# An encoder block on one core: top-64 token search in two halves, latents projected and split in the neighbourhood branch

## The chip, the core and the metric

The kernel runs on one core of a Trainium2 chip. The metric is the device time of one execution in microseconds (us), as the median of several. PE is TensorE, DVE VectorE, ACT ScalarE, POOL GpSimd, SP SyncE, whose queue issues nearly all transfers.

## What is computed

One layer on 512 tokens of width 1024, in float32:

```python
n = rmsnorm(h, g_mix)
q_na, k_na, v_na, c_q, c_kv, k_rope, q_mem, gate_logits = split(n @ w_in)
y_na = neighbourhood_attention(q_na, k_na, v_na, na_rpb)      # 8 heads of 64
q = rmsnorm(c_q, q_norm) @ w_uq        # 384 -> 8 heads of 64 + 32 rotary
kv = rmsnorm(c_kv, kv_norm) @ w_ukv    # 256 -> 8 heads of 64 keys + 64 values
y_mla = attention(q, [k_nope, rotary(k_rope)], v)
y_mem = memory_attention(q_mem, mem)   # 4 heads of 128, 256 memory tokens
h = h + (gate0 * (y_na @ w_o_na) + gate1 * (y_mla @ w_o_mla) + gate2 * (y_mem @ w_o_mem)) @ w_out
aff = softmax(rmsnorm(h, g_ffn) @ w_router + b_router)        # 512 x 16
g, idx = top_k(aff.T, 64)              # each of 16 experts takes its 64 best tokens
y = (silu(xs @ w_gate) * (xs @ w_up)) @ w_down * g            # xs = the chosen rows
out = rmsnorm(h + scatter_add(y, idx), g_final)
```

## The kernel before

Products that need accuracy are made of three matmuls: each operand is split into a high part (type fp32r, written by ACT) and a low part (the rest, by DVE), and high x high, high x low and low x high are added up in one PSUM bank (`passes`, L1039). So every weight matrix is loaded raw by SP (`load_job`, one of two buffers of 1 MB), its high half is made by ACT (L804) and its low half by DVE (L1420), for normal jobs in four quarters.

`plan` (L96) writes out one list of steps, and each engine walks through it and does its part of each step. Attention goes in units: 32 of the neighbourhood branch (`na`, numbers 0 to 31), 8 of the memory branch (`mem`, 32 to 39) and 32 of the latent branch (`mla`, 40 to 71). A step "unit" u issues the scores of block u on PE, their maximum and the scaling of block u-1 on DVE and the exponential on ACT; the step "turn" transposes the probabilities of block u-1 and multiplies those of block u-4 by the values. `weave` (L126) spreads fillers, other PE work, evenly between unit and turn. A projection of 8 k-chunks is a filler in four parts of 6 matmuls (`pieces`). Where a job ends (`end`), the split of the job after next is queued, a quarter for each unit that follows; what is left of it is put right ahead of the first tile that uses it.

Phase 0 weaves 33 fillers into the 32 units of `na`: the rest of the values, the query latents (`cq`), the memory queries, the sum of squares of the query latents (`ssq`, L1237) and their normalisation on DVE (`norm`: four reciprocals of 128 columns, L1448, then a gain for each chunk, L1452). Into the 13 steps of `mem` (numbers 32 to 44, five of them to drain) it weaves 19: the key latents (`ckv`), their `ssq`, the rotary key (`kpe`) and the rotary part of the queries (`uqpe`). A rotation (`rotate`, L1455) is four dependent DVE operations. `("latent", a, b)` splits the normalised latents into high (ACT) and low (DVE, L1525). After the drain follow, with nothing beside them, the split of the key latents, four query tiles (`uq`), the split of the position parts (`pe_split`, L846 and L1530) and four key tiles (`uk`). Then the latent branch, the gates and output projections, and the routing.

The routing: the router logits are transposed and scaled, softmax over 16 experts gives `aff`, which PE transposes to 16 partitions x 512 tokens in a PSUM bank. The search (L1643) takes 8 rounds of the 8 largest (`max`), their indices (`max_index`) and their replacement by -1 (`match_replace`), each on all 512. Values and indices go back through PE, GpSimd gathers the chosen rows from HBM (L792, 128 rows for two experts), and the experts run in pairs. SP streams 16 x 12 MB of expert weights from the moment the merged branches are done (L669) on, in an order written out in `LOAD_ORDER`, each into a buffer that must be free: before the first expert runs, room is for experts 0 and 1 only; the last quarter of expert 1's first down chunk waits for the first gather (L723), the next load for the first expert's first matmuls (L692).

Of the kernel before, what the change touches and what calls it, by code (L numbers as in the profile page):

```python
# [95 lines left out]
def plan():  # L96
# [20 lines left out]
    def tile(kind, args, j=None):  # L117
        steps.append(("tile", kind, args, j, 0))
# [67 lines left out]
    behind = 4 * 4  # L186
    woven.insert(behind, [("tile", "ssq", ("q",), None, 0)])
# [5 lines left out]
    woven = []  # L193
    j = job("in", C_CKV, 256, KB)
    for i in range(2):
        woven += pieces("ckv", (i, i), j, KB, 2)
    woven[-1].append(("end", j))
    woven.insert(2, [("rope_load",)])
    j = job("kr", 0, P, KB)
    norms = [("norm", "kv", n) for n in range(NORM_PARTS + 2)]  # L200
    key = pieces("kpe", (), j, KB, 2)
    woven += [[("tile", "ssq", ("kv",), None, 0)], key[0] + norms[0:1], key[1] + norms[1:3], key[2] + norms[3:5],
              norms[5:6] + [("latent", 0, 3)] + key[3] + [("end", j)]]
# [6 lines left out]
    j_pe, j = j, job("uq", 0, NA_W, Q_RANK // P)  # L210
    j_kv = job("ukv", 0, 1024, KV_RANK // P)
    for g in range(4):
        tile("uq", (g,), j)
        if g == 1:
            steps.append(("end", j_pe))
    steps += [("end", j), ("pe_split",)]
    for g in range(4):
        tile("uk", (g,), j_kv)
# [29 lines left out]
    for n, st in enumerate(steps):  # L248
# [9 lines left out]
        if queued and (st[0] == "latent" or st[0] in ("tile", "part") and st[3] == queued[0][1]):  # L258
            ordered += queued
            queued = []  # L260
# [64 lines left out]
def build(nc, ins, out):  # L325
# [53 lines left out]
    with ExitStack() as ctx:  # L379
# [30 lines left out]
        cq_hi = at("cq_hi", [P, 3, S], 168 * K, F32R)  # L410
        cq_lo = at("cq_lo", [P, 3, S], 174 * K, F32R)
        ckv_hi = at("ckv_hi", [P, 2, S], 180 * K, F32R)
        ckv_lo = at("ckv_lo", [P, 2, S], 184 * K, F32R)
# [4 lines left out]
        kp_hi = [at(f"kp_hi{i}", [P, S], (156 + 2 * i) * K, F32R) for i in range(2)]  # L418
        kp_lo = [at(f"kp_lo{i}", [P, S], (160 + 2 * i) * K, F32R) for i in range(2)]
        qp_hi = [at(f"qp_hi{i}", [P, S], off * K, F32R) for i, off in enumerate((136, 164))]  # L420
        qp_lo = [at(f"qp_lo{i}", [P, S], off * K, F32R) for i, off in enumerate((138, 166))]
# [29 lines left out]
        aff_t = at("aff_t", [N_EXP, S], 198 * K)  # L451
        R = 176 * K
        aff = at("aff", [P, TB, N_EXP], R)
        top_v = at("top_v", [N_EXP, P], R + 256)
        top_i = at("top_i", [N_EXP, CAP], R + 768, U32)
# [121 lines left out]
        def probs_out(eng, u, which):  # L577
# [5 lines left out]
            if u == first and GROUPS[g][:2] == ("mla", 0):  # L583

                eng.wait_ge(acc_done, acc_at["vmla", TB - 1] + 1)
            elif u == first and g >= 2:

                eng.wait_ge(acc_done, y_acc[g - 2] + (2 if GROUPS[g - 2][0] == "mem" else 1))
# [208 lines left out]
        def _(act):  # L797
# [26 lines left out]
            for n, st in enumerate(steps):  # L824
# [12 lines left out]
                if st[0] == "latent":  # L837

                    act.wait_ge(latent_ready, 5 if st[2] == 5 else 3)

                    act.wait_ge(acc_done, n_phase[0] if st[2] == 5 else y_acc[4] + 2)
# [959 lines left out]
```

## Time and profile before

| | us |
|---|---|
| median of 3 runs | 1087.1 |
| lowest, highest | 1085.57, 1091.54 |
| the profiled execution | 1086.08 |
| its span, first to last instruction | 1084.3 |
| PE busy | 970.4 |
| DVE busy | 443.7 |
| ACT busy | 312.3 |

Busy times are sums over the whole span. A share of the span says little here, since the stages have different limits; the table is to be read with the windows by stage and with the chain of waits, which follows back from the last instruction what each piece of work waited for. The granted clock of PE has two levels, 1.2 and 2.4 GHz, shown as 0.50 and 1.00, and a mean between them is a mixture over time. A matmul's record overlaps that of the next, so its price is the distance of starts.

### The profile page before, as it was taken

The numbers are of one execution on the slowest core, as the hardware profiler recorded it, in microseconds if no ns is written. First come the engines' busy times: TensorE is split into PE (matmuls) and PEld (weight loads), VectorE is DVE, ScalarE is ACT, GpSimd is POOL, SyncE is SP. The second block draws the span as 40 slices with busy tenths as digits, with TensorE's granted clock in tenths as the row PEclk, the third lists the DMA queues.
The fourth block names the chain that finished last, engine by engine and source line by source line (L and its number), as shares of the span: only waits on it lengthen the run. The fifth ranks groups of instructions, "written<-read, shape, count | busy, mean of one in ns | idle before, by whom it ended". The sixth has DMA issues, their size and how long they took to land.

```text
span 1084.3 us, 12396 instructions
## 1 busy us (share of the span) xinstructions
PE 970.4 (89%) x4995; PEld 594.4 (55%) x4995; DVE 443.7 (41%) x757; ACT 312.3 (29%) x573; POOL 36.0 (3%) x30
## 2 busy tenths in 40 slices
PE   5899999987899999999999189999999989899885
PEld 4788776765677888888786033333333333333222
DVE  3621567676574233335431813232323232323224
ACT  4722556554564323233432100101101010000004
POOL 0180000000000000000000000000000000000000
PEclk9999999989999999999999689999999999989998
DMA  9423120212100452322387789999999999999993
GB/s 295 137 79 97 39 79 20 64 40 95 35 28 2 123 144 86 108 87 79 116 337 322 291 318 432 426 426 428 426 429 427 430 426 429 428 430 427 427 424 120
DMA packets 55896, 258.92 MB, mean 239 GB/s; under 512 B 4366, under 2 KB 33451, under 8 KB 43051
## 3 DMA queue, kind: packets, MB, share of 16 engines
q1 hardware_dynamic: 54410, 253.56, 59.2%
q0 software_dynamic: 1152, 4.19, 1.0%
q8 instruction: 32, 0.52, 0.2%
q10 hardware_dynamic: 288, 0.53, 0.2%
q14 instruction: 14, 0.11, 0.0%
HBM read 254.08 MB, written 4.19 MB: 238 GB/s over the span
## 4 chain that ended last, share of the span: by engine, by line
PE 68%; DMA 16%; DVE 8%; ACT 4%; issue 3%; SPq 1%; ACTq 0%; DVEq 0%; POOLq 0%
PE bank L1323 13%; DMA gu_w<-in_w_up 12%; PE bank L1044 10%; PE bank L1045 10%; PE bank L1046 10%; PE bank L1358 8%; DMA down_w<-in_w_down 2%; PE bank L1087 2%; PE bank L1121 2%; PE bank L1078 2%; PE bank L1302 2%; PE bank L1174 1%; PE bank L1175 1%; PE bank L1176 1%; DMA w_raw<-in_w_mem_kv 1%
## 5 line engine op out<-in xcount | busy, mean ns | idle before, releaser
L1323 PE MATMUL bank<-gu_w,xs_t 128*64 128x512 f32 x1024 | 236.1, 608 | 13.1 <-DMA gu_w<-in_w_gate 11.9
L1323 PEld LDWEIGHTS bank<-gu_w,xs_t 128*64 128x64 f32 x1024 | 71.4, 139 | 160.7 <-issue 138.4
L1420 DVE TENSOR_TENSOR w_lo<-w_raw,w_hi 128x2048 fp32r<-128x2048 f32 (+4 forms) x71 | 97.4, 1372 | 144.0 <-ACT w_hi L804 144.0
L1044 PE MATMUL bank<-nt_hi,w_hi 128*128 128x512 f32 x336 | 137.0, 408 | 3.6 <-DVE nt_lo L1580 1.9
L1046 PE MATMUL bank<-nt_hi,w_lo 128*128 128x512 f32 x336 | 132.3, 394 | 0.0
L1045 PE MATMUL bank<-nt_lo,w_hi 128*128 128x512 f32 x336 | 132.2, 394 | 0.0
L1358 PE MATMUL bank<-down_w,hidden_t 128*64 128x512 f32 x464 | 105.3, 604 | 7.8 <-ACT hidden_t L990 5.9
L1674 DVE TENSOR_TENSOR h_tok<-bank,h_tok 128x512 f32<-128x512 f32 x120 | 74.4, 683 | 25.7 <-PE bank L1302 25.7
L804 ACT ACTIVATE w_hi<-w_raw 128x2048 fp32r<-128x2048 f32 (+4 forms) x71 | 80.5, 1137 | 8.9 <-PE bank L1176 7.4
L1044 PEld LDWEIGHTS bank<-nt_hi,w_hi 128*128 128x128 f32 x336 | 63.8, 190 | 22.0 <-issue 8.6
L1046 PEld LDWEIGHTS bank<-nt_hi,w_lo 128*128 128x128 f32 x336 | 63.8, 190 | 13.6
L1358 PEld LDWEIGHTS bank<-down_w,hidden_t 128*64 128x64 f32 x464 | 32.7, 138 | 70.3 <-issue 61.5
L1045 PEld LDWEIGHTS bank<-nt_lo,w_hi 128*128 128x128 f32 x336 | 64.1, 191 | 12.6 <-issue 0.2
L1691 DVE SCALAR_TENSOR_TENSOR ye_lo<-bank,slot_gain,ye_hi 128x512 fp32r<-128x512 f32 x16 | 12.0, 751 | 133.0 <-ACT ye_hi L995 133.0
L1680 DVE TENSOR_TENSOR silu_s<-silu_s,bank 128x512 f32<-128x512 f32 x16 | 11.0, 688 | 115.0 <-ACT silu_s L988 115.0
L990 ACT ACTIVATE hidden_t<-bank 128x512 f32<-128x512 f32 x16 | 9.6, 597 | 166.0 <-PE bank L1338 166.0
L988 ACT ACTIVATE silu_s<-bank 128x512 f32<-128x512 f32 x16 | 9.6, 598 | 137.3 <-PE bank L1323 137.3
L995 ACT ACTIVATE ye_hi<-bank,slot_gain 128x512 fp32r<-128x512 f32 x16 | 11.0, 687 | 117.7 <-PE bank L1358 115.5
L1087 PE MATMUL bank<-ident,probs 128*128 128x128 f32 x240 | 38.0, 281 | 2.4 <-DVE probs L1491 2.0
L1087 PEld LDWEIGHTS bank<-ident,probs 128*128 128x128 f32 x240 | 28.7, 142 | 15.6 <-DVE probs L1491 7.3
L969 ACT ACTIVATE gate_s<-bank 128x512 f32<-128x512 f32 x24 | 14.4, 598 | 78.6 <-PE bank L1046 78.6
L1491 DVE TENSOR_SCALAR probs<-probs,soft_r 128x256 f32<-128x256 f32 (+2 forms) x80 | 32.9, 420 | 2.6
(259 smaller groups left out, 1358.1 us busy)
## 6 DMA issues: line engine op xcount, KB each, us to landing
gu_w<-in_w_up SPq DMA_DIRECT2D x32, 2048.0 KB, 29.6
gu_w<-in_w_gate SPq DMA_DIRECT2D x31, 2048.0 KB, 28.8
down_w<-in_w_down SPq DMA_DIRECT2D x29, 2048.0 KB, 21.8
w_raw<-in_w_in SPq DMA_DIRECT2D x22, 1024.0 KB, 5.0
w_raw<-in_w_mem_kv SPq DMA_DIRECT2D x4, 1024.0 KB, 9.5
w_raw<-in_w_out SPq DMA_DIRECT2D x4, 1024.0 KB, 5.0
last_down<-in_w_down_last SPq DMA_DIRECT2D x4, 1024.0 KB, 22.5
x_tok<-in_x SPq DMA_DIRECT2D x4, 512.0 KB, 11.6
```

What stands on the lines that cost most here:

```text
L804: act.activation(w_hi[j % 2][:, part], w_raw[j % 2][:, part], ACT.Copy).then_inc(w_hi_ready, end - q)
L1044: pe.matmul(ps, l_hi, r_hi, start=(k == 0), stop=False)
L1045: pe.matmul(ps, l_hi, r_lo, start=False, stop=False)
L1046: last = pe.matmul(ps, l_lo, r_hi, start=False, stop=(k == n_k - 1))
L1078: last = pe.matmul(SC[(u + hp) % 3][:], q[part, rows], k[part, :], start=(n == 0), stop=(n == 5))
L1087: last = pe.transpose(TR[u % 2][:, P * j:P * j + P], probs[u % 3][:, P * j:P * j + P], ident[:])
L1121: last = pe.matmul(ps[64 * hp:64 * hp + 64, cols], v[:, kt, c0:c0 + 64], buf[:, hp, j, cols], start=(j == 0), stop=(j == len(kts) - 1))
L1323: last = pe.matmul(bank[m][CAP * hf:CAP * hf + CAP, :], xs_t[:, 4 * c + k, rows], gu_w[i][2 * m + c][:, k, HALF * hf:HALF * hf + HALF], st ...
L1358: last = pe.matmul(bank[4][CAP * hf:CAP * hf + CAP, :], hidden_t[:, k, CAP * c:CAP * c + CAP], w[:, HALF * hf:HALF * hf + HALF], start=(c ...
L1420: dve.tensor_tensor(w_lo[j % 2][:, part], w_raw[j % 2][:, part], w_hi[j % 2][:, part].bitcast(F32), ALU.subtract).then_inc(w_lo_ready, end ...
L1491: last = dve.tensor_scalar(probs[u % 3][:, part], probs[u % 3][:, part], soft_r[:, u % 4, hp:hp + 1], None, ALU.mult)
L1674: dve.tensor_tensor(h_tok[:, t, cols], tok_banks(e, t)[hf][:], h_tok[:, t, cols], ALU.add).then_inc(summed, 1)
```

## The change

It has two parts that do not depend on each other.

The plan. The key latents are now projected, and their sum of squares taken, among the fillers of `na` (42 in place of 33), between the second and the third memory-query projection; the high and low parts of the query latents are made there too, one chunk to a step, and two of the four reciprocals of the key latents. Into the 13 steps of `mem` go now 13 fillers: `kpe` in four parts with the rest of the key latents' normalisation, two `uqpe` tiles, four `uq` tiles, the split of the position parts and three of four key tiles; only `uk` 1 stands alone behind them. To that end the split latents have buffers of their own (in the free space at 207 KB and over their raw values), and some waits fall or change.

The search. `aff` is laid out as 128 x 4 x 32 with zeros in the upper 16 of each 32, in the block order 0, 2, 1, 3, so that two transposes give 64 partitions x 256: partitions 0 to 15 hold the experts' first 256 tokens, 32 to 47 their last 256. The rounds run on both at once over 256 elements. Then the two sorted lists of 64 are merged: the larger of entry i of one and entry 63-i of the other, with its index.

```diff
-    for c in range(2):
-        j = job("in", C_QM + 256 * c, 256, KB)
+    for kind, c0, first in (("qmem", C_QM, 0), ("ckv", C_CKV, 0), ("qmem", C_QM + 256, 2)):
+        j = job("in", c0, 256, KB)
         for i in range(2):
-            woven += pieces("qmem", (2 * c + i, i), j, KB, 2)
+            woven += pieces(kind, (first + i, i), j, KB, 2)
+            if kind == "qmem" and i == 0:
+                woven.append([("tile", "ssq", ("kv" if first else "q",), None, 0)])
         woven[-1].append(("end", j))
...
-    for n, place in enumerate((17, 18, 19, 20, 25, 26, 27)):
+    for n, place in enumerate((17, 18, 19, 20, 22, 23, 24)):
         woven[place].append(("norm", "q", n))
+    for i, place in enumerate((26, 27, 28)):
+        woven[place].append(("latent", i, i + 1))
+    for n, place in enumerate((35, 37)):
+        woven[place].append(("norm", "kv", n))
     weave(0, range(na, mem), beside + woven)
...
+    woven = pieces("kpe", (), job("kr", 0, P, KB), KB, 2)
+    woven[0] += [("rope_load",), ("norm", "kv", 2)]
+    woven[1].append(("norm", "kv", 3))
+    woven[2].append(("norm", "kv", 4))
+    woven[3] += [("end", woven[3][0][3]), ("norm", "kv", 5)]
     j = job("uq", NA_W, 256, Q_RANK // P)
-    pe_parts = pieces("uqpe", (0, 0), j, 3, 1) + pieces("uqpe", (1, 1), j, 3, 1)
-    woven += pe_parts
+    woven += [[("tile", "uqpe", (0, 0), j, 0), ("latent", 3, 5)], [("tile", "uqpe", (1, 1), j, 0), ("end", j)]]
+    j = job("uq", 0, NA_W, Q_RANK // P)
+    woven += [[("tile", "uq", (g,), j, 0)] for g in range(4)]
+    woven[-1] += [("end", j), ("pe_split",)]
+    j_kv = job("ukv", 0, 1024, KV_RANK // P)
+    woven += [[("tile", "uk", (g,), j_kv, 0)] for g in (2, 3, 0)]
     weave(0, range(mem, mla + DRAIN), woven)
-    steps.append(("latent", 3, 5))
...
+    tile("uk", (1,), j_kv)
...
-            for t in range(TB):
-                last = pe.transpose(bank[2][0:N_EXP, P * t:P * t + P], aff[:, t, :], ident[:])
+            for b in range(2):
+                last = pe.transpose(bank[2][0:CAP, P * b:P * b + P], aff[:, 2 * b:2 * b + 2, :].rearrange("p a e -> p (a e)"), ident[:])
...
             for r in range(CAP // 8):
-                v8, i8 = top_v[:, 8 * r:8 * r + 8], top_i[:, 8 * r:8 * r + 8]
-                left = bank[2][0:N_EXP, :] if r == 0 else aff_t[:]
+                v8, i8 = half_v[:, 8 * r:8 * r + 8], half_i[:, 8 * r:8 * r + 8]
+                left = bank[2][0:CAP, 0:S // 2] if r == 0 else aff_t[:]
...
-            for r in range(2):
-                last = dve.tensor_copy(top_f[:, CAP * r:CAP * r + CAP], top_i[:])
-            last.then_inc(top_ready, 1)
-            dve.tensor_copy(top_v[:, CAP:2 * CAP], top_v[:, 0:CAP]).then_inc(top_ready, 1)
+            dve.tensor_copy(other_v[:], half_v[2 * N_EXP:3 * N_EXP, ::-1])
+            link(dve.tensor_copy(half_f[:], half_i[:]))
+            dve.tensor_tensor(kept[:], half_v[0:N_EXP, :], other_v[:], ALU.is_ge)
+            link(dve.tensor_scalar(other_f[:], half_f[2 * N_EXP:3 * N_EXP, ::-1], float(S // 2), None, ALU.add))
+            dve.tensor_tensor(top_v[:].rearrange(pairs, a=2), twice(half_v), twice(other_v), ALU.max).then_inc(top_ready, 1)
+            link(dve.tensor_tensor(half_f[0:N_EXP, :], half_f[0:N_EXP, :], other_f[:], ALU.subtract))
+            link(dve.tensor_tensor(half_f[0:N_EXP, :], half_f[0:N_EXP, :], kept[:], ALU.mult))
+            dve.tensor_tensor(top_f[:].rearrange(pairs, a=2), twice(half_f), twice(other_f), ALU.add).then_inc(top_ready, 1)
```

On DVE, at the end of the memory branch, this is the order before. `y_mem_lo` is a result of the memory branch, `cq_lo` the low query latents, rope the rotation:

```order
L1491 TENSOR_SCALAR probs_108<-probs_108,soft_r 128x256 x2
L1439 TENSOR_TENSOR y_mem_lo_119<-bank,y_mem_hi_118 128x512
L1439 TENSOR_TENSOR y_mem_lo_125<-bank,y_mem_hi_124 128x512
L1420 TENSOR_TENSOR w_lo_55<-w_raw_51,w_hi_53 128x192
L1448 RECIPROCAL rms_root<-rms_root 128x128
L1452 SCALAR_TENSOR_TENSOR c_kv<-c_kv,gain_t,rms_root 128x512
L1420 TENSOR_TENSOR w_lo_55<-w_raw_51,w_hi_53 128x192
L1452 SCALAR_TENSOR_TENSOR c_kv<-c_kv,gain_t,rms_root 128x512
L1525 TENSOR_TENSOR cq_lo<-c_q,cq_hi 128x512 x3
L1458 STREAM_SHUFFLE rope_b<-bank 128x512
L1459 TENSOR_TENSOR rope_b<-rope_b,rope_cs 128x512
```

All softmax operations of the memory blocks lie ahead of these rows. The order of the change has the rotations between them; from step 35 to step 37 it reads, from the first rotation on:

```order
L1455 STREAM_SHUFFLE rope_b<-bank 128x512
L1456 TENSOR_TENSOR rope_b<-rope_b,rope_cs 128x512
L1457 TENSOR_TENSOR rope_a<-bank,rope_cs 128x512
L1459 TENSOR_TENSOR k_rot<-rope_a,rope_b 128x512
L1449 SCALAR_TENSOR_TENSOR c_kv<-c_kv,gain_t,rms_root 128x512
L1476 TENSOR_REDUCE soft_m<-bank 128x2
L1485 RECIPROCAL soft_r<-soft_s 128x2
L1488 TENSOR_SCALAR probs_110<-probs_110,soft_r 128x256 x2
L1436 TENSOR_TENSOR y_na_lo_135<-bank,y_na_hi_134 128x512
L1417 TENSOR_TENSOR w_lo_56<-w_raw_52,w_hi_54 128x384
L1455 STREAM_SHUFFLE rope_b<-bank 128x512
L1456 TENSOR_TENSOR rope_b<-rope_b,rope_cs 128x512
```

The low query latents are no longer there, since they are made in `na`; the rotation of the key and that of the first queries each follow a block's softmax.

On DVE, the end of the search before, from the last replacement on:

```order
L1649 MATCH_REPLACE aff_t<-top_v,aff_t 16x512
L1646 MAX top_v<-aff_t 16x8
L1647 MAX_INDEX top_i<-top_v,aff_t 16x8
L1651 CAST top_f<-top_i 16x64 x2
L1653 COPY top_v<-top_v 16x64
L1656 CAST slot_tok<-bank 64x8 x2
```

And in the change:

```order
L1648 MATCH_REPLACE aff_t<-half_v,aff_t 64x256
L1645 MAX half_v<-aff_t 64x8
L1646 MAX_INDEX half_i<-half_v,aff_t 64x8
L1655 COPY other_v<-half_v 16x64
L1656 CAST half_f<-half_i 64x64
L1657 TENSOR_TENSOR kept<-half_v,other_v 16x64
L1658 TENSOR_SCALAR other_f<-half_f 16x64
L1659 TENSOR_TENSOR top_v<-half_v,other_v 16x128
L1660 TENSOR_TENSOR half_f<-half_f,other_f 16x64
L1661 TENSOR_TENSOR half_f<-half_f,kept 16x64
L1662 TENSOR_TENSOR top_f<-half_f,other_f 16x128
L1665 CAST slot_tok<-bank 64x8 x2
```

The rounds stand as before with 256 for 512 columns; eight operations have taken the place of three between the last index and what waits for PE.

## Rows read from the trace of the kernel before

**Rows 1.** The page, its second part: GB/s in 40 slices of 27.1 us

```profile
GB/s 295 137 79 97 39 79 20 64 40 95 35 28 2 123 144 86 108 87 79 116 337 322 291 318 432 426 426 428 426 429 427 430 426 429 428 430 427 427 424 120
```

**Rows 2.** Windows: us, PE, PEld, DVE, ACT, POOL busy (x), PEclk, DMA share, GB/s

```profile
113.80:200.20 86.40, 82.65 (x509) 60.09 (x507) 62.05 (x152) 48.42 (x124) 0.00 (x0) 0.98 0.16 48
200.20:276.20 76.00, 62.33 (x263) 46.05 (x260) 49.17 (x93) 36.91 (x83) 0.00 (x0) 0.91 0.23 73
234.40:276.20 41.80, 28.13 (x93) 20.04 (x92) 29.83 (x45) 15.14 (x25) 0.00 (x0) 0.84 0.31 101
620.50:632.80 12.30, 6.14 (x20) 3.11 (x22) 2.32 (x9) 0.00 (x0) 2.06 (x2) 0.50 0.51 163
632.80:1052.50 419.70, 385.92 (x1836) 138.31 (x1832) 118.76 (x192) 36.52 (x52) 5.62 (x6) 0.99 1.00 425
```

**Rows 3.** Chain that ended last: start us, us, what

```profile
236.76 1.82 DVE cq_lo L1525 x3
...
622.52 4.45 DMA xs_cur<-hn_rows,slot_tok
```

**Rows 4.** Timeline of PE, memory stage: start, us, what [idle before <-releaser]

```profile
221.36 1.88 PE L1237 MATMUL bank<-square,ones 128*128 128x512 f32 x4
...
238.71 0.77 PE L1044 MATMUL bank<-cq_hi,w_hi 128*128 128x512 f32 x1 [4.29 <-DVE cq_lo L1525]
...
253.48 0.47 PE L1044 MATMUL bank<-cq_hi,w_hi 128*128 128x512 f32 x1 [3.98 <-issue]
...
255.47 0.63 PE L1044 MATMUL bank<-cq_hi,w_hi 128*128 128x512 f32 x1
...
256.75 0.63 PE L1044 MATMUL bank<-cq_hi,w_hi 128*128 128x512 f32 x1
...
259.27 0.39 PE L1044 MATMUL bank<-cq_hi,w_hi 128*128 128x512 f32 x1
...
262.67 0.39 PE L1044 MATMUL bank<-cq_hi,w_hi 128*128 128x512 f32 x1
...
271.65 0.79 PE L1044 MATMUL bank<-ckv_hi,w_hi 128*128 128x512 f32 x1 [2.94 <-DVE kn_lo L1598]
```

**Rows 5.** Groups of DVE, 200.2 to 276.2: busy us, mean ns | idle before <-releasers

```profile
L1479 DVE TENSOR_REDUCE soft_m<-bank 128x2 f32<-128x512 f32 x8 | 5.5, 691 | 7.8 <-PE bank L1062 7.8
L1491 DVE TENSOR_SCALAR probs<-probs,soft_r 128x256 f32<-128x256 f32 x17 | 5.3, 351 | 0.3
...
L1458 DVE STREAM_SHUFFLE rope_b<-bank 128x512 f32<-128x512 f32 x3 | 2.2, 731 | 0.0
```

**Rows 6.** Timeline of PE, longest waits of the neighbourhood stage, and the search

```profile
134.84 0.77 PE L1044 MATMUL bank<-nt_hi,w_hi 128*128 128x512 f32 x1 [1.77 <-DVE w_lo L1420]
...
193.21 0.66 PE L1121 MATMUL bank<-probs_t,v_na 128*64 128x128 f32 x8 [0.96 <-DVE y_na_lo L1439]
...
620.91 0.28 PE L1282 MATMUL bank<-ident,top_v 16*128 16x16 f32 x1 [18.00 <-DVE top_v L1653]
```

**Rows 7.** Groups of DVE, 602 to 621; then its timeline, 171 to 175

```profile
L1646 DVE MAX8 top_v<-aff_t 16x8 f32<-16x512 f32 x7 | 4.8, 682 | 0.2
L1649 DVE MATCH_REPLACE8 aff_t<-top_v,aff_t 16x512 f32<-16x512 f32 x6 | 4.0, 663 | 0.0
...
L1638 DVE TENSOR_TENSOR aff<-aff,row_stat 128x64 f32<-128x64 f32 x1 | 0.2, 225 | 0.0
...
171.69 0.55 DVE L1477 TENSOR_REDUCE soft_m<-probs 128x1 f32<-128x384 f32 x1
...
174.13 0.42 DVE L1477 TENSOR_REDUCE soft_m<-probs 128x1 f32<-128x256 f32 x1
```

**Rows 8.** Timeline of SP, which issues the weight loads

```profile
606.09 0.45 SPq L722 DMA_DIRECT2D more_down<-in_w_down  x1
```

**Rows 9.** The page, its sixth part: KB each, us from issue to landing

```profile
more_down<-in_w_down SPq DMA_DIRECT2D x1, 1536.0 KB, 13.9
...
xs_cur<-hn_rows,slot_tok POOLq DMA_INDIRECT x8, 10.8
```

More of the change, by code:

```diff
@@ L194, in plan @@
[L194 to L203, printed above, removed]
@@ L204, in plan @@
-    j = job("uq", NA_W, 256, Q_RANK // P)
-    pe_parts = pieces("uqpe", (0, 0), j, 3, 1) + pieces("uqpe", (1, 1), j, 3, 1)
-    woven += pe_parts
-    weave(0, range(mem, mla + DRAIN), woven)
-    steps.append(("latent", 3, 5))
[L210 to L218, printed above, removed]
+    woven = pieces("kpe", (), job("kr", 0, P, KB), KB, 2)
@@ L257, in plan @@
             continue
-        if queued and (st[0] == "latent" or st[0] in ("tile", "part") and st[3] == queued[0][1]):
+        if queued and st[0] in ("tile", "part") and st[3] == queued[0][1]:
             ordered += queued
@@ L417, in build @@
         kn_lo = [at(f"kn_lo{g}", [P, S], (142 + 4 * g) * K, F32R) for g in range(4)]
[L418 to L421, printed above, removed]
+        kp_hi = [at(f"kp_hi{i}", [P, S], T + 2 * i * K, F32R) for i in range(2)]
+        kp_lo = [at(f"kp_lo{i}", [P, S], T + (4 + 2 * i) * K, F32R) for i in range(2)]
+        qp_hi = [at(f"qp_hi{i}", [P, S], off, F32R) for i, off in enumerate((136 * K, T + 8 * K))]
+        qp_lo = [at(f"qp_lo{i}", [P, S], off, F32R) for i, off in enumerate((138 * K, T + 10 * K))]
         q_rot = [at(f"q_rot{i}", [P, S], (112 + 2 * i) * K) for i in range(2)]
@@ L450, in build @@
         logit_t = at("logit_t", [N_EXP, S], 196 * K)
-        aff_t = at("aff_t", [N_EXP, S], 198 * K)
+        aff_t = at("aff_t", [CAP, S // 2], 198 * K)
         R = 176 * K
-        aff = at("aff", [P, TB, N_EXP], R)
-        top_v = at("top_v", [N_EXP, P], R + 256)
-        top_i = at("top_i", [N_EXP, CAP], R + 768, U32)
+        aff = at("aff", [P, TB, 2 * N_EXP], R)
+        top_v = at("top_v", [N_EXP, P], R + 512)
+        B = 204 * K + 512
+        half_v = at("half_v", [CAP, CAP], B)
+        half_i = at("half_i", [CAP, CAP], B + 256, U32)
+        half_f = at("half_f", [CAP, CAP], B + 512)
+        other_v = at("other_v", [N_EXP, CAP], B + 768)
+        other_f = at("other_f", [N_EXP, CAP], B + 1024)
+        kept = at("kept", [N_EXP, CAP], B + 1280)
         top_f = at("top_f", [N_EXP, P], R + 1024)
@@ L582, in probs_out @@
             first = next(v for v in range(GROUPS[g][2], GROUPS[g][3]) if copier(v) == which)
-            if u == first and GROUPS[g][:2] == ("mla", 0):
-                eng.wait_ge(acc_done, acc_at["vmla", TB - 1] + 1)
-            elif u == first and g >= 2:
+            if u == first and g >= 2:
                 eng.wait_ge(acc_done, y_acc[g - 2] + (2 if GROUPS[g - 2][0] == "mem" else 1))
@@ L848, in _ @@
                     act.wait_ge(rotated, 3)
-                    act.wait_ge(latent_ready, 10)
+                    act.wait_ge(acc_done, acc_at["uq", 3] + 1)
                     for i in range(2):
@@ L1189, in _ @@
                             pe.wait_ge(pe_ready, 4)
-                            wait_read(pe, acc_at["uk", 3] + 1)
+                        if UNITS[u][0] == "mla" and u == GROUPS[group_of(u)][2]:
+                            wait_tile_read(pe, acc_at["uk", UNITS[u][1]])
                         if UNITS[u][0] == "mla":
@@ L1624, in _ @@
             scale_h((0, 1))
+            link(dve.memset(aff[:], 0.0))
             dve.wait_ge(bias_in, 16)
             dve.wait_ge(logit_tok, 1)
+            real = aff[:, :, 0:N_EXP]
             for t in range(TB):
[L1629 removed]
+                last = dve.scalar_tensor_tensor(aff[:, 2 * (t % 2) + t // 2, 0:N_EXP], bank[1][:, N_EXP * t:N_EXP * t + N_EXP], stat[:, 20 + t:21 + t], route_b[:],
                                                 ALU.mult, ALU.add)
             link(last)
[L1632 to L1633 removed]
+            link(dve.tensor_reduce(row_stat[:, 0, :], real, AX.X, ALU.max))
+            dve.tensor_tensor(real, real, row_stat[:, 0, :].unsqueeze(2).broadcast_to([P, TB, N_EXP]), ALU.subtract).then_inc(soft_in, 1)
             scale_h((2,))
             dve.wait_ge(soft_exp, 1)
[L1636 removed]
+            link(dve.tensor_reduce(row_stat[:, 1, :], real, AX.X, ALU.add))
             link(dve.reciprocal(row_stat[:, 2, :], row_stat[:, 1, :]))
[L1638 removed]
+            dve.tensor_tensor(real, real, row_stat[:, 2, :].unsqueeze(2).broadcast_to([P, TB, N_EXP]), ALU.mult).then_inc(aff_ready, 1)
             scale_h((3,))
```

29 lines of the change are left out of this document (13 added, 16 removed).

## The prediction

> **What bounds the kernel now.** First the 40 slices of the page [rows 1]: up to slice 20 the DMA moves mostly 20 to 150 GB/s, from there on 290 to 430, and from slice 25 to the last but one it stays at 420 to 440. The windows by stage [rows 2] say the same: from 632.8 to 1052.5 us the DMA share is 1.00 at 425 GB/s. This is the stream of expert weights, and the end hangs on it. What happens before moves the end only if it moves the stream, so I look for what the stream waits for.
>
> Going back: the stream's first chunks leave once the merged branches are done, and until there TensorE (PE) is busy almost throughout, except in one place. The memory stage and what follows it up to the first latent scores, 200.2 to 276.2, is 76.0 us with PE busy for 62.3; all 13.7 us of idleness lie after 234.4, where the granted clock is 0.84 on the mean, so its lower level (1.2 of 2.4 GHz) holds for 0.32 of 41.8 us, 13.4 us [rows 2]. The chain of waits has there the low halves of the query latents [rows 3], which by the order of VectorE stand behind reciprocals, two gains and the last memory blocks; PE waits 4.29 us for them, then 3.98 and 2.94 for weight halves and position parts [rows 4].
>
> The second place is the search, for which PE idles 18.00 us up to 620.91 [rows 6] with only VectorE at work. Meanwhile the DMA works off three loads, the last of them issued at 606.09 and landed 13.9 us later, at 620.0 [rows 8, 9]. The next one waits for the gather of token rows, issued at 622.52 after the search and there 4.45 us later [rows 3]; in 620.5 to 632.8 the DMA share is 0.51 [rows 2], 6.0 us of idleness in a stream that is the bound from then on.
>
> **The latents, term by term.** Nothing is computed less; the count of matmuls is the same. (a) 48 projection matmuls of the key latents and one sum of squares go into the neighbourhood branch. A matmul costs 0.227 us there (15 in 3.40 us [rows 4]), so 48 cost 10.9; the sum of squares is busy for 1.88 [rows 4]; with hand-offs I take 12.9 us. They leave the memory stage and come back in the neighbourhood stage: nothing gained by themselves. (b) The memory stage needs, of PE, 76.0 - 13.7 idle - 5.5 for the low clock - 12.9 moved = 43.9 us. The 5.5: a matmul at the lower level takes 0.427 us against 0.227 [rows 4], so 13.4 us cost at most 6.7, and part of that time is idle and loses nothing. (c) Does VectorE let PE run through? A memory block costs it a maximum of 0.69, two scalings of 0.35 and a reciprocal, less overlaps 1.4 us; a rotation is four operations of 0.69 to 0.73, 2.8 us [rows 5]. By the new order, block step 35 carries softmax, a split quarter (0.3), the key rotation and a gain (0.7): 5.2 us; step 36 softmax, last neighbourhood result (0.6), split (0.5), a rotation, two key latents (1.3): 6.6; step 37 softmax, three splits (1.4), a rotation: 5.6. Together 17.4 us, where PE has 10.0 (scores 0.75, transposes 0.45, fillers of 1.4 to 2.1, once values of 0.8). In the other ten steps of the stage VectorE has about what PE has. So PE is starved there by about 7.4 us, and I add 2 for hand-offs between ScalarE and VectorE at the end (key tile high, low, first scores; one such hand-off is the wait of 2.94 us now). Stage after: 43.9 + 7.4 + 2.0 = 53.3 us, 22.7 less than now.
>
> (d) The neighbourhood stage gets 12.9 us longer. Of its own waits PE has 3.8 us now [rows 2], the largest on weight splits (1.77) and on a result that VectorE was late with (0.96) [rows 6]. The new order puts the last two split quarters of one job directly ahead of their first use in step 6, and reciprocals or gains beside split quarters in steps 16 and 20 to 22, where VectorE then has some 25 us against PE's 22. More PE work per step is on the other side. I take 2 us more loss; bounds: 2 us less (VectorE no longer late) and 8 more. (e) The load of the rotary table moves with its step from 33 to 32; it is needed in step 35, some 9 us later, against 3.4 us of landing, nothing. The weight loads on SyncE follow the splits in the new order of jobs; each has more than a step of room: nothing. Key rotation now stands in step 35 behind a wait for the last neighbourhood values, which PE reaches at the end of that step; behind it on VectorE stand a gain and the next block's maximum. That is inside the 2 us of (c). (f) The query and key position parts and the split of the first output weights no longer stand alone between matmuls; they are in (c).
>
> Sum of the latents: 22.7 - 12.9 - 2.0 = **7.8 us** earlier. Bounds: 18 (no starving at all, no loss in (d)) and 0 (starving and loss twice and more as large).
>
> **The search.** 8 rounds of maximum and index and 7 of replacement are 23 operations over 512 elements, of 0.66 to 0.68 us each with a short load of 0.08 ahead of most [rows 7]. No row has one over 256. The nearest: a row reduction over 384 takes 0.55 and over 256 0.42 [rows 7], 0.13 for 128, so 0.26 less for each: 6.0 us. Bounds: nothing (if the width did not matter) and half of each, 7.8; I take 6.0, since 0.13 for 128 puts 512 elements at 0.53 of the 0.68. That it runs on 64 partitions in place of 16 costs nothing: the rows on 128 are no dearer. Added behind it: eight operations on 64 or 128 elements for three. A small one takes 0.23 [rows 7]; five in a dependent row and three overlapped make 1.4, the old three, independent of each other, 0.5: 0.9 more, at most 1.5. Two transposes fewer ahead of it: 0.2 less. The fill of the affinities with zeros stands ahead of a wait for PE's transposed logits and hides in it. VectorE is done 5.3 us earlier, the gather issued at 617.2.
>
> How much reaches the stream? Now the gather starts on idle DMA engines. Then it starts while the load of 606.09 still has up to 2.8 us to go (all in today's times). Free of it, it keeps its 4.45 us: 5.3 gained; if it must wait for it, it lands at 624.5: 2.5 gained. I take **4.2 us**. What follows (eight transposes, then the first expert's matmuls, then the release of the next load) is a fixed row behind the gather, and the idleness of 6.0 us has room for it.
>
> On this the Trainium skill, DMA: Bandwidth & Descriptors, Issuing engines are not separate DMA queues, says that transfers started by ScalarE, SyncE or GpSimd end on the same 16 engines and interleave. The row that bears on it: eight gathers land after 10.8 us in the median [rows 9], and the one on idle engines after 4.45. By the page the gain would be the smaller, the more of the load is left; it is rival C.
>
> **Sum.** The profiled execution took 1086.1 us with a span of 1084.3. 1086.1 - 7.8 - 4.2 = 1074.1. The median of the three runs stands 1.0 above that execution, so I forecast **1075 us**. The stream's own 420 us, the experts' PE work and the last 32 us stay as they are. A measurement of this kernel can tell about 0.5% (5.4 us) from no change.
>
> **Rivals.** (A) PE is never starved in the memory stage, VectorE working its load off in PE's longer steps: for it speaks that the sums of the whole stage are nearly equal (about 45 us each); against, that they are not equal in steps 35 to 37. Latents 18: 1065 us. (B) VectorE is the bound from step 16 on: for it speaks its 62 us in 86 now [rows 2], and that each split quarter stands behind the maximum, the exponential and the ScalarE half; against, that each step got more PE work. Latents 0: 1083. (C) The gather lands as late as its later fellows, 10.8: it costs 6.3 more, the search brings 5.3 less 6.3, a loss of 1.0. For it speaks the row, against it that the later ones meet full queues and this one a nearly empty one. 1080. (D) The searches over 256 cost what those over 512 cost, so the change does not do what it says: search a loss of 0.7, 1080. Against it the slope of the reductions. (E) The slower side: the memory stage with short VectorE waits in every step keeps PE's clock at its lower level. The rows of now: the three waits of 4.29, 3.98 and 2.94 us lie in the stretch with the mean of 0.84 [rows 2, 4]. If all matmuls from step 35 on, some 29 us, ran at 1.2 GHz, the stage would take 29 us more: 1104 us. It decides from 12 us of added time on, 12 us of matmuls at the higher level run at the lower, which would eat both gains. Against it: the waits I expect are 1 to 3 us each and end after step 38, and the neighbourhood stage with its waits of up to 1.77 us kept a mean of 0.98 [rows 2, 6].
> The Trainium skill, TensorE: Matmul & The Clock Gate, HAM oscillation — how this bites in real kernels, tells of a kernel whose bursts between waits each began at the lower clock; (E) is that course.
>
> **Numbers.** Forecast 0.55, A 0.12, B 0.13, C 0.12, D 0.04, E 0.04. The range takes in A, C and D and leaves out E and most of B: 1064 to 1082. Faster by over 0.5% (below 1081.7): the forecast, A, C, D, less what lies near the edge: 0.84. Within 0.5%: most of B, 0.12. Slower: E, 0.04.
>
> **What would show it.** The stretch from the first memory scores to the first latent scores near 53 us, with PE idle mostly in three steps around the rotations and waiting there for VectorE; the neighbourhood stage 15 us longer; search operations of 0.42 us, VectorE from first maximum to last addition 12.7 us; gather 5 to 6 us; the stream from the experts' start unchanged at 425 GB/s. Wrong if the clock in the memory stage stays below 0.85, if the neighbourhood stage grows by over 20 us, or if the expert stretch gets longer by what was gained before it.

## The result, and the profile after

| | before | after |
|---|---|---|
| median of ten runs each, us | 1088.23 | 1081.17 |
| lowest, highest | 1084.72, 1091.54 | 1079.14, 1085.36 |
| the profiled execution, its span | 1086.08, 1084.3 | 1081.27, 1079.4 |

The ratio of after to before is 0.9940, with a 95% interval of 0.9923 to 0.9957. The same kernel in a later series, beside the experiments, gave 0.9975, with 0.9959 to 0.9991. So the change is worth 3 to 7 us where the forecast had 12. The time lies just inside the range given, 1064 to 1082; the effect is about half of what was forecast, or less, so the sum has a wrong term.

The windows by stage answer to [rows 2]; columns as there. The first is the neighbourhood stage from its first scores (107.7; before, 108.4) to the first memory scores, the second the memory stage up to the first latent scores, the third its part from 234 on, the fourth the stretch of the gather, the last the stream.

```profile
107.70:218.10 110.40, 102.81 (x603) 75.26 (x602) 70.28 (x168) 60.17 (x147) 0.00 (x0) 0.97 0.14 45
218.10:276.20 58.10, 45.68 (x208) 33.83 (x208) 43.24 (x89) 28.64 (x75) 0.00 (x0) 0.91 0.19 64
234.00:276.20 42.20, 30.21 (x124) 21.52 (x122) 31.47 (x61) 21.93 (x51) 0.00 (x0) 0.88 0.20 70
616.00:627.70 11.70, 6.06 (x20) 3.08 (x22) 2.01 (x7) 0.00 (x0) 2.06 (x2) 0.50 0.79 275
627.70:1047.00 419.30, 386.52 (x1833) 138.55 (x1832) 118.29 (x191) 36.55 (x52) 5.62 (x6) 0.98 1.00 424
```

The memory stage fell from 76.0 to 58.1 us, that is by 17.9. The kernel before has this window for its neighbourhood stage, counted from the same point:

```profile
108.40:200.20 91.80, 88.05 (x551) 65.15 (x550) 64.88 (x159) 52.18 (x133) 0.00 (x0) 0.98 0.15 45
```

It grew from 91.8 to 110.4, by 18.6. The two cancel: the first latent scores come at 276.2 in both, since the neighbourhood stage also began 0.7 us earlier in this execution. The timeline of SP has the first load of expert weights and the load behind the gather, before:

```profile
546.82 0.98 SPq L652 DMA_DIRECT2D gu_w<-in_w_gate  x2
...
626.99 0.33 SPq L724 DMA_DIRECT2D more_down<-in_w_down  x1
```

and after:

```profile
546.80 0.98 SPq L647 DMA_DIRECT2D gu_w<-in_w_gate  x2
...
621.98 0.33 SPq L719 DMA_DIRECT2D more_down<-in_w_down  x1
```

From the order of the latents nothing reaches the stream in this execution. What arrives is the search's part: the load behind the gather is issued 5.0 us earlier, and the span is 4.9 us shorter. The stream takes its 419.3 us at 424 GB/s, as before.

Where the latents' gain went is seen in PE's timeline of after, at the two long waits (columns as in [rows 4]):

```profile
134.61 0.77 PE L1040 MATMUL bank<-nt_hi,w_hi 128*128 128x512 f32 x1 [4.05 <-DVE w_lo L1417]
135.17 0.63 PE L1041 MATMUL bank<-nt_lo,w_hi 128*128 128x512 f32 x1
135.60 0.63 PE L1042 MATMUL bank<-nt_hi,w_lo 128*128 128x512 f32 x1
...
249.03 0.77 PE L1040 MATMUL bank<-cq_hi,w_hi 128*128 128x512 f32 x1 [10.26 <-issue]
249.59 0.63 PE L1041 MATMUL bank<-cq_lo,w_hi 128*128 128x512 f32 x1
250.02 0.63 PE L1042 MATMUL bank<-cq_hi,w_lo 128*128 128x512 f32 x1
```

The first wait answers to the 1.77 us of [rows 6]: a part of the second query-latent tile in step 6 waits for the last quarters of its own weights' low half. The second is new. The releaser reads "issue", that is, the profile names nobody, so it must be found on the other engines. Behind each wait the matmuls start 0.43 us apart, the lower clock, where 0.23 is the full one.

What the 10.26 us are is told by DVE's timeline of after, from the end of the neighbourhood branch on:

```profile
237.31 0.69 DVE L1436 TENSOR_TENSOR y_na_lo<-bank,y_na_hi 128x512 fp32r<-128x512 f32 x1 [0.85 <-ACT y_na_hi L898]
237.92 0.55 DVE L1417 TENSOR_TENSOR w_lo<-w_raw,w_hi 128x384 fp32r<-128x384 f32 x1
...
238.39 0.73 DVE L1455 STREAM_SHUFFLE rope_b<-bank 128x512 f32<-128x512 f32 x1
...
241.22 1.28 DVE L1522 TENSOR_TENSOR ckv_lo<-c_kv,ckv_hi 128x512 fp32r<-128x512 f32 x2
...
244.61 0.56 DVE L1417 TENSOR_TENSOR w_lo<-w_raw,w_hi 128x384 fp32r<-128x384 f32 x1 [0.78 <-ACT w_hi L799]
...
245.09 0.72 DVE L1455 STREAM_SHUFFLE rope_b<-bank 128x512 f32<-128x512 f32 x1
...
247.91 1.02 DVE L1417 TENSOR_TENSOR w_lo<-w_raw,w_hi 128x384 fp32r<-128x384 f32 x2
```

The lines at L1417 are the four quarters of the low half of the 384-row query weights. The first is made at 237.9, right behind it stands a whole query turn, then the key latents, a softmax, the second quarter, another turn, and the last two end at 248.9. PE starts the first query tile 0.1 us later. Each quarter needs 0.5 us; they took 11.0 us to go by.

The search, in the groups of DVE between 602 and 617 (they answer to [rows 7]); then its first maximum, first and last operation of the merge in DVE's timeline; then the gather in the chain of waits (to [rows 3]):

```profile
L1645 DVE MAX8 half_v<-aff_t 64x8 f32<-64x256 f32 x7 | 2.9, 420 | 0.2
L1646 DVE FIND_INDEX8 half_i<-half_v,aff_t 64x8 uint32<-64x256 f32 x7 | 2.9, 409 | 0.0
L1648 DVE MATCH_REPLACE8 aff_t<-half_v,aff_t 64x256 f32<-64x256 f32 x6 | 2.4, 400 | 0.0
```

```profile
602.79 0.42 DVE L1645 MAX8 half_v<-bank 64x8 f32<-64x256 f32 x1
...
614.21 0.18 DVE L1655 COPY other_v<-half_v 16x64 f32<-16x64 f32 x1
...
615.76 0.28 DVE L1662 TENSOR_TENSOR top_f<-half_f,other_f 16x128 f32<-16x128 f32 x1
```

```profile
617.71 4.25 DMA xs_cur<-hn_rows,slot_tok
```

### The profile page after: what moved, and what is told of

It reads as the page before. It is cut to its first block, busy times and chain, and to the rows that moved or that the text cites. A ratio compares the mean times of both kernels' runs of the same rounds, so it can differ in the third digit from the quotient of the medians.

```text
span 1079.4 us, 12405 instructions
## 1 busy us (share of the span) xinstructions
PE 966.8 (90%) x4993; PEld 590.9 (55%) x4993; DVE 439.7 (41%) x769; ACT 312.9 (29%) x579; POOL 36.0 (3%) x30
## 4 chain that ended last, share of the span: by engine, by line
PE 69%; DMA 16%; DVE 6%; ACT 3%; issue 3%; SPq 1%; ACTq 0%; DVEq 0%; POOLq 0%
PE bank L1320 13%; DMA gu_w<-in_w_up 12%; PE bank L1040 11%; PE bank L1041 10%; PE bank L1042 10%; PE bank L1355 8%; DMA down_w<-in_w_down 2%; PE bank L1083 2%; PE bank L1074 2%; PE bank L1117 2%; PE bank L1299 2%; PE bank L1170 1%; PE bank L1172 1%; PE bank L1171 1%; DMA w_raw<-in_w_mem_kv 1%
## 5 line engine op out<-in xcount | busy, mean ns | idle before, releaser
L1417 DVE TENSOR_TENSOR w_lo<-w_raw,w_hi 128x512 fp32r<-128x512 f32 (+4 forms) x77 | 98.3, 1277 | 145.3 <-ACT w_hi L799 145.2
L799 ACT ACTIVATE w_hi<-w_raw 128x512 fp32r<-128x512 f32 (+4 forms) x77 | 81.7, 1064 | 8.7 <-PE bank L1172 7.4
L1040 PEld LDWEIGHTS bank<-nt_hi,w_hi 128*128 128x128 f32 x336 | 63.6, 189 | 26.4 <-issue 12.9
L594 ACT ACTIVATE probs_t<-bank 128x512 f32<-128x512 f32 (+2 forms) x63 | 32.9, 524 | 6.4 <-PE bank L1083 6.4
## 6 DMA issues: line engine op xcount, KB each, us to landing
x_tok<-in_x SPq DMA_DIRECT2D x4, 512.0 KB, 11.4
```

Of the source, the lines that this page charges most:

```text
L594: eng.activation(dst, src, ACT.Copy).then_inc(pt_done[0], 1)
L799: act.activation(w_hi[j % 2][:, part], w_raw[j % 2][:, part], ACT.Copy).then_inc(w_hi_ready, end - q)
L1040: pe.matmul(ps, l_hi, r_hi, start=(k == 0), stop=False)
L1417: dve.tensor_tensor(w_lo[j % 2][:, part], w_raw[j % 2][:, part], w_hi[j % 2][:, part].bitcast(F32), ALU.subtract).then_inc(w_lo_ready, end ...
```

## The experiments

The theory after the comparison: the search carries all of the gain; what the order of the latents saves in the memory stage it loses at two places where a weight split stands too late on VectorE. The main rival: the two sums of VectorE's work are the bound, in whatever order, as rival B of the prediction had it.

**The parts alone.** `search_only` is the kernel before with the new search (layout of `aff`, two transposes, rounds over 256, merge); `plan_only` is the changed kernel with the old search.

```diff
-        aff_t = at("aff_t", [N_EXP, S], 198 * K)
+        aff_t = at("aff_t", [CAP, S // 2], 198 * K)
...
-                left = bank[2][0:N_EXP, :] if r == 0 else aff_t[:]
+                left = bank[2][0:CAP, 0:S // 2] if r == 0 else aff_t[:]
```

> The kernel before with the search in halves alone, its order of steps unchanged. Theory (the search carries all of the gain): 5 to 6 us under the kernel before, the next layer's first load issued about 5 us earlier at the end of the routing, the stream's first expert load at 546.8 as before. Rival (the reordered latents carry a part that only shows in the median): 2 to 3 us under it, and the other half in the run of the order alone.

> The change without the search in halves: latents and query and key tiles in the new places, the old search. Theory (what the memory stage gives is all lost in the neighbourhood stage, 18 us, and in the memory stage, 58 us): the first latent scores at 276.2 and the time within 1 us of the kernel before. Rival (the new order gains in the median and the profile hides it): 3 us or more under it.

Measured: `search_only` 1080.26 us, ratio 0.9937 (0.9917 to 0.9958), 6.9 us by the ratio with the expected 5 to 6 inside the interval; `plan_only` 1085.6, ratio 0.9991 (0.9974 to 1.0008), 1.0 us. The rival's 3 us are 0.28%, just outside that interval; a smaller gain of the order is not excluded. In `search_only` gather and next load stand at 618.84 and 623.26, 4.42 us apart, in the old order's 622.52 and 626.99 they were 4.47 apart; its first expert load is issued at 547.94, 1.1 later than before, so against that point its search gives 4.9 us. The windows of `plan_only` are those of the change:

```profile
107.40:217.90 110.50, 102.85 (x603) 75.34 (x602) 70.28 (x168) 60.19 (x147) 0.00 (x0) 0.97 0.15 45
217.90:276.10 58.20, 45.77 (x208) 33.89 (x208) 43.24 (x89) 28.62 (x75) 0.00 (x0) 0.91 0.19 64
```

**The two splits, one by one.** Both are the changed kernel with one line of `plan` edited, which lets more than one queued quarter through at certain steps. PE's instructions and their order stay the same; the quarters only go earlier through ScalarE and VectorE.

```diff
         if queued and st[0] == "unit":
-            ordered.append(queued.pop(0))
+            ordered += [queued.pop(0) for _ in range(min(len(queued), {36: 4}.get(st[1], 1)))]
```

`uq_split_early` has `{36: 4}`, `cq_split_early` has `{4: 2, 5: 2}`.

> The change with all four split quarters of the 384-row query weights at step 36, so that none stands behind the second query turn on VectorE. Theory (TensorE's 10.3 us wait ahead of the first query tile is the place of that split in VectorE's order): the wait falls by 3 to 5 us, the memory stage from 58.0 to 53 to 55, the time to 0.990 of the kernel before. Rival (VectorE's total of work in steps 35 to 37 is the bound, in whatever order): the wait changes its name, the stage stays at 57 to 59 and the time at 0.994.

> The change with the split quarters of the weights of the second query-latent tile two to a step in steps 4 and 5, instead of the last two in step 6 behind the part that needs them. Theory (the 4.0 us wait at 134.6 and the low clock behind it are the 3 us that the neighbourhood stage took beyond what was moved into it): that wait falls under 1 us, the neighbourhood stage from 110.4 to 106 to 108, the time to 0.991. Rival (the next wait takes its place, or ScalarE's two extra quarters hold the softmax of step 5): the stage stays above 109.5, the time at 0.994.

Measured: `uq_split_early` 1076.78 us, ratio 0.9904 (0.9879 to 0.9929); `cq_split_early` 1077.2, ratio 0.9914 (0.9891 to 0.9937). In the first, the DVE timeline has the four quarters in one piece ahead of the turn, and PE's timeline has 1.20 us in place of 10.26, then a new wait in step 37 for the probabilities:

```profile
237.82 1.95 DVE L1417 TENSOR_TENSOR w_lo<-w_raw,w_hi 128x384 fp32r<-128x384 f32 x4
```

```profile
239.88 0.47 PE L1040 MATMUL bank<-cq_hi,w_hi 128*128 128x512 f32 x1 [1.20 <-issue]
245.20 0.66 PE L1083 MATMUL bank<-ident,probs 128*128 128x128 f32 x4 [2.99 <-DVE probs L1488]
```

The expectation named 3 to 5 us for that wait; it fell by 9.1, and 3.0 came back one step later, where VectorE's remaining load shows. Of the stage itself the theory had the size: 53.2 us (218.0 to 271.2), 4.8 less. Everything behind it comes 4.9 us earlier (first expert load 541.94). So the starving that the order had caused was not VectorE's total but what stood ahead of one split.

In `cq_split_early` PE waits 1.12 us in step 6 instead of 4.05 (under 1 was expected), and the clock stays up. Windows of PE, first of the changed kernel, then of this one (us, PE busy, PEclk, DMA share, GB/s):

```profile
130.00:135.00 5.00, 0.95 (x4) 0.81 0.00 0
135.00:140.00 5.00, 5.00 (x14) 0.51 0.68 213
```

```profile
130.00:135.00 5.00, 3.88 (x20) 1.00 0.11 13
135.00:140.00 5.00, 5.00 (x35) 1.00 0.58 200
```

```profile
109.40:214.40 105.00, 100.23 (x603) 73.40 (x603) 70.14 (x168) 60.01 (x147) 0.00 (x0) 1.00 0.16 47
```

The last is its neighbourhood stage: 105.0 us, 5.4 less than 110.4, below the 106 to 108 expected. 2.8 of it is idleness (110.4 - 102.81 = 7.6, now 4.8), 2.6 is PE's busy time (102.8 to 100.2), which is the clock: 14 matmuls started in those 5 us, 35 without the wait. The 2.9 us by which the wait shrank gave nearly twice as much. In the whole run only 3.8 us arrive at the first expert load (542.98), since this execution's neighbourhood stage starts 1.7 us later, at 109.4; more on that start below.

The change did not run beside these two. Their intervals overlap that of its first series (0.9923 to 0.9957), so their times alone prove little; the lengths of the stages carry the reading, and the run with both edits, further below, has the change in its own series.

**The length of VectorE's queue.** `no_query_turn` is the changed kernel without the shuffle and the first multiply of the two query turns (the rotated queries lack their second half).

```diff
-                link(dve.stream_shuffle(rope_b[:], src, swap))
-                link(dve.tensor_tensor(rope_b[:], rope_b[:], rope_cs[:, 1, :], ALU.mult))
+                full and link(dve.stream_shuffle(rope_b[:], src, swap))
+                full and link(dve.tensor_tensor(rope_b[:], rope_b[:], rope_cs[:, 1, :], ALU.mult))
```

> The change without the shuffle and the first multiply of the two query turns (2 x 1.45 us of VectorE in steps 36 and 37 are left out, so the rotated queries lack their second half). Theory (one chain on VectorE ends the 10.3 us wait, so it counts every operation ahead of the last split quarter): the wait falls by 2.9 us to 7.4, the time to 0.991 of the kernel before. Rival (the wait is set by the split quarters on ScalarE, whose order is not touched): the wait stays above 9.5 us and the time at 0.994.

Measured: PE waits 7.25 us in place of 10.26 and the memory stage is 55.0 us (220.8 to 275.8) in place of 58.1, so 2.9 us of VectorE's work taken away give 3.0 to 3.1 us. The chain on VectorE is shown to set the end of that wait; the rival on ScalarE's side falls. Of the run, 1079.66 us and 0.9938 (0.9914 to 0.9963) were measured, against 1082.28 and 0.9975 for the change in the same series: 3 to 4 us less, with intervals that just overlap. The 0.991 expected was reckoned from 0.994.

> The change itself, beside the others on the same chip: 0.994 of the kernel before.

It gave 1082.28 us, 0.9975 (0.9959 to 0.9991), 3.5 thousandths above the first series. The two intervals do not meet, so two series of one kernel can lie further apart than their intervals say. The series of experiments ran on different chips; whether that is the cause is not shown. Differences of 4 us between runs of different series are therefore not read here.

**The same edit in the kernel before.** `before_cq_early` has `{4: 2, 5: 2}` in the old order.

> The kernel before with the same edit in steps 4 and 5 alone. Theory (the same split stands late in the kernel before too, with a wait of 1.77 us and a clock of 0.68 in the 5 us behind it, where the change has 4.05 us and 0.51): the wait goes and the clock stays up, 2 to 3 us under the kernel before. Rival (this wait costs only its own length): 1 to 1.8 us under it. Second rival (the softmax steps on VectorE set the pace there): no change.

Measured: 1086.22 us, 1.0005 (0.9987 to 1.0022). The wait of 1.77 us is gone, the neighbourhood stage takes 91.3 us where it took 91.8, and the run gained nothing. The number is that of the second rival, and part of its mechanism shows: PE's waits for probabilities grew from 0.7 to 1.7 us in the stage. The other part is the clock. Windows of PE in the kernel before, in `search_only` (the same order) and in this one:

```profile
135.00:140.00 5.00, 5.00 (x20) 0.68 0.67 213
...
190.00:195.00 5.00, 3.30 (x22) 1.00 0.08 8
```

```profile
135.00:140.00 5.00, 5.00 (x33) 1.00 0.63 206
...
190.00:195.00 5.00, 4.19 (x18) 0.66 0.31 79
```

```profile
135.00:140.00 5.00, 5.00 (x34) 1.00 0.00 0
...
190.00:195.00 5.00, 4.97 (x23) 0.66 0.28 79
```

Each has one stretch at the lower clock, but not at the same wait: once behind the 1.77 us in step 6, twice behind the 0.76 and 0.96 us near the stage's end. The reason for expecting 2 to 3 us, that the low clock belongs to the wait in step 6, does not hold for a wait this short.

**Both splits.** `both_splits_early` has `{4: 2, 5: 2, 36: 4}`; `both_splits_again` is the same kernel in a later series. `plan_both_splits` is the same with the old search. `both_latent_later` moves in addition the split of the key-value latents, `("latent", 3, 5)`, from step 36 to 38:

```diff
-    woven += [[("tile", "uqpe", (0, 0), j, 0), ("latent", 3, 5)], [("tile", "uqpe", (1, 1), j, 0), ("end", j)]]
+    woven += [[("tile", "uqpe", (0, 0), j, 0)], [("tile", "uqpe", (1, 1), j, 0), ("end", j)]]
...
-    woven += [[("tile", "uq", (g,), j, 0)] for g in range(4)]
+    woven += [[("tile", "uq", (g,), j, 0)] + [("latent", 3, 5)] * (g == 0) for g in range(4)]
```

> The change with both edits on the splits: the quarters of the second query-latent tile's weights in steps 4 and 5, and all four of the 384-row query weights in step 36. Theory (two separate waits in two stages, each on the path): 4.9 and 3.8 us from the two single runs add up, 8 to 9 us under the change, the neighbourhood stage 106.6 and the memory stage 54, the time at 0.986 to 0.987 of the kernel before. Rival (the later stages have slack of their own, so that only the larger of the two counts): 0.990.

> The change with both edits on the splits once more, beside the other two on the same chip: 0.9855 to 0.989 of the kernel before.

> The change with both edits on the splits, but with the old search, so that the order of the latents stands alone and unspoilt. Theory (the order of the latents is worth what the forecast gave it, 7.8 us, once its two split waits are gone): 7 to 9 us under the kernel before, 0.992 to 0.9935. Rival (the two edits only pay beside the new search): 0.996 to 1.000.

> The change with both edits on the splits, and the split of the key-value latents (two copies of ScalarE, 1.15 us, and two subtractions of VectorE, 1.28 us) moved from step 36 to step 38. Theory (VectorE still paces steps 36 and 37): TensorE's 3.0 us wait for the probabilities in step 37 falls by 1.3 us, the memory stage from 53.2 to 52, 1 us under the version with both edits, which these rounds may not resolve. Rival (VectorE catches up nowhere before step 40, and the 1.28 us only come back there): the stage is unchanged.

| kernel | us | ratio, 95% | neighbourhood, memory stage |
|---|---|---|---|
| both_splits_early | 1069.88 | 0.9855, 0.983 to 0.988 | 105.0, 53.2 |
| both_splits_again | 1071.53 | 0.9854, 0.9838 to 0.987 | 105.0, 53.2 |
| plan_both_splits | 1076.64 | 0.9894, 0.9875 to 0.9912 | 105.0, 53.2 |
| both_latent_later | 1072.53 | 0.9855, 0.9835 to 0.9876 | 105.0, 54.8 |

The two edits add up, and the version with both beats the kernel before by 1.45% and the change by some 1%; against the 0.9975 of the change in the first version's own series the intervals lie well apart. Expected were 8 to 9 us under the change; the stages give 10.3 (5.4 and 4.9), the ratios of that series 13. Its two stages, in windows of `both_splits_again`:

```profile
106.10:211.10 105.00, 100.27 (x604) 73.40 (x603) 70.16 (x168) 60.03 (x147) 0.00 (x0) 1.00 0.16 47
211.10:264.30 53.20, 44.81 (x208) 32.28 (x208) 42.76 (x89) 28.24 (x75) 0.00 (x0) 1.00 0.22 70
```

The memory stage has the same length at another clock, in `uq_split_early`:

```profile
218.00:271.20 53.20, 46.14 (x206) 33.59 (x206) 42.82 (x89) 28.24 (x75) 0.00 (x0) 0.97 0.22 70
```

Behind the 2.99 us wait for the probabilities the matmuls ran at the lower clock for a while there, in `both_splits_early` and in `plan_both_splits`, but not in `both_splits_again`. PE was busy 1.3 us longer, and the stage took 53.2 us all the same, since its waits were shorter by as much: for the low half of a query tile 0.75 us instead of 1.51, for the probabilities 5.2 in all instead of 5.8. Where PE soon waits for VectorE again, the lower clock cost nothing; behind step 6, where PE's next wait of over 0.7 us comes at 202, it cost its 2.6 us.

Against before these are 13.2 more and 22.8 less, 9.6 us gained; with the 5.0 of the search that makes 14.6, and 1.45% of 1087 is 15.8. `plan_both_splits` shows the order of the latents by itself: 11.5 us, 10 to 14 by its interval. That is more than the 7 to 9 expected, so theory and rival both missed; the 9.6 of the stages lie at the interval's end. Part of the rest may be the start of the latent stage (last section); no run isolates it.

`both_latent_later` missed: PE's longest wait for probabilities fell from 3.0 to 1.8 us, as expected, but the wait for the low half of a query tile grew to 2.7 us (0.75 to 1.51 with the split in step 36), and the memory stage took 54.8 us, 1.6 more. The 1.28 us were only moved to where VectorE was just as late.

## Why the prediction was wrong

*What bounds the kernel:* right. The stream's 419 us did not move, and every gain measured reached the end through the moment at which it starts or the gather lands.

*The search:* right in mechanism; one small term was too low. Operations of 0.40 to 0.42 us in place of 0.66 to 0.68, as forecast (0.42), and the rounds saved the 6.0 us of the sum (11.4 us for 17.5). First maximum to last addition took 13.25 us (602.79 to 616.04), 0.55 more than the 12.7 forecast, 0.4 of it in the eight operations of the merge: 1.83 us (from 614.21) where I had 1.4. VectorE was done 4.8 us earlier (the gather issued at 617.71 for 622.52), not 5.3. But all of it arrived: 5.0 us against 4.2. Rivals C and D fall: C had the gather land after 10.8 us. The load was issued at 605.97 and lands 14.3 us later, at 620.3, so the two overlapped for up to 2.6 us, and the gather took 4.25 us, where it had taken 4.45 alone and I expected 5 to 6.

The Trainium skill, DMA: Bandwidth & Descriptors, Issuing engines are not separate DMA queues, has transfers of all engines interleave. By that rule the gather need not wait for the load to end, and the trace agrees: behind the load's landing at 620.3 its 4.45 us would have ended at 624.7, and it landed at 621.96.

*(e) and (f):* no wait on the rotary table or on the split of the position parts shows in PE's list of waits of after, as forecast.

*(a), the tiles moved:* right. Without the two late splits the neighbourhood stage is 13.2 us longer, the forecast was 12.9 for the work and 2.0 for losses.

*(c), the memory stage:* here the first term failed. The forecast was 53.3 us, with 7.4 of starving over steps 35 to 37 and 2 of hand-offs; measured 58.1. Of the 4.8 too many, 3.0 are idleness of PE (12.4 us for 9.4) and 1.8 its busy time (45.7 for 43.9). I had counted VectorE's work (17.4 us; the same stretch took 19.7, from 229.25 to 248.93, with three waits of 0.62 to 0.85 for ScalarE's high halves in it) against PE's, as if PE lost only the difference. But PE takes its work in order, and all that stood behind the first query tile stood behind the last quarter of its split, that is behind two turns, the key latents and a softmax. So PE ran dry at one go for 10.26 us and then began at the lower clock. With the quarters ahead of the turns the stage takes 53.2 us. That this is the forecast's 53.3 is in part chance, with 7.1 to 8.4 us of idleness where 9.4 were forecast; and it is the stage of an order that the change did not have.

*(d), the neighbourhood stage:* the second term that failed. The text named the place, the last two quarters directly ahead of their use in step 6, and priced it, together with all else, at 2 us. It cost 5.4 in two nearly equal halves, idleness and clock; the stage grew by 18.6 where 14.9 were forecast. The wait itself could be read off the order: ScalarE's half, VectorE's half and the softmax between the two quarters; I did not add them up.

So the sum for the latents, 7.8 us, came out near 0 (0 in the profile, 1.0 by the ratio of `plan_only`), which is rival B's result (chance 0.13) but not its mechanism: B had VectorE as the bound from step 16 on, and letting six quarters through earlier gives 10 us back. The lower ends of (c) and (d) together were held possible, but not as the likeliest. That the time still lies inside the range is owed to the search and to the range's width, not to the sum for the latents.

*(E), the clock:* the slower side did not come. Mean clock in the memory stage 0.91, in its later part 0.88, above the 0.85 named. But the clock was part of the failed terms: 2.6 us in step 6, shown by `cq_split_early`. Behind the 10.26 us eight matmuls start 0.43 instead of 0.23 apart, which makes 1.6 us by reckoning; no run takes the clock away there and leaves the wait.

The Trainium skill, TensorE: Matmul & The Clock Gate, HAM oscillation — how this bites in real kernels, has a wait between bursts make the next burst start at the lower clock. Here the trace agrees for the waits of 4.05 and 10.26 us; for those of 0.76 to 2.99 us it held in some executions and not in others.

## What to carry to other kernels

When work is reordered on an in-order engine, don't compare the sums of two engines over a stage. Take each consumer's first instruction, walk back on the producer's queue to the last thing it needs, and add up all that stands ahead of it. A small cheap operation (a 0.5 us quarter of a weight split) that many matmuls wait for belongs ahead of long ones that nobody waits for yet (2.8 us turns). And where PE has no later wait that takes up the slack, a wait of some 4 us can cost up to twice its length, as what follows starts at the lower clock: here 5.4 us for 2.9 of wait.

## What the runs showed of the hardware

Short waits drop the clock in some executions only. After 1.77 us of idleness in the same place of the same order the clock was 0.68 in one execution and 1.00 in another, and the drop then came behind waits of 0.76 to 0.97 us at 190; the wait of 2.99 us in the memory stage was followed by a low stretch in three executions of four, and the wait of 4.05 us in each of the five that had it.

The intake ahead of the neighbourhood stage, whose instructions are the same in all kernels of this study, ended between 106.1 and 112.6 us. In the longest, `plan_both_splits`, PE waited 3.0 us for the gain rows' transfer and the clock stood at 0.84 and 0.85 between 40 and 60 us; in the shortest it waited for none and kept 1.00. A profile's absolute times can thus be off by more than the whole effect sought; the lengths of the stages repeated to 0.3 us.

After the old memory stage the latent stage began at the lower clock in two executions of three. From the first latent scores to the first expert load it took 270.6 us in the profile of before, but 272.7 in `search_only` and in `before_cq_early`; windows of `search_only`:

```profile
275.20:547.90 272.70, 270.30 (x1494) 217.83 (x1495) 122.38 (x175) 112.24 (x181) 1.17 (x2) 0.99 0.26 78
270.00:280.00 10.00, 7.73 (x23) 5.36 (x24) 4.07 (x8) 1.38 (x3) 0.00 (x0) 0.50 0.20 71
```

In all ten executions of the new order it took 270.6 to 270.7. The old order has a wait of 2.94 us shortly before [rows 4] and one of 1.61 right ahead of the first latent scores; the last wait of the new one, 1.62 us, lies 6.5 us ahead of them. The one profile of before that the forecast worked from had shown the good case.

The eight-wide search operations cost 0.26 us less on 64 partitions x 256 than on 16 x 512, which is just what the row reductions' slope of 0.13 for 128 elements gives. So the fourfold number of partitions shows no cost of its own; no run has the one width on both.
